# Late attention in three steps a pair on a fixed grid of FFN units, with the top-k rounds spread evenly

## The edit

In the late part the side work up to the attention is woven into the first 16 FFN units. From unit 17 on, each unit is followed by one attention step, three a pair: logits, then maxima and exponentials, then turns, so a block takes 12 units. The rounds of blocks 5 to 7 are spread by their costs over the first 36 of these units. `with_turns` gives all other attention its turns step right behind step 1, as before; the engines run step 1 (maxima, exponentials) and step 2 (turns) as separate steps.

```diff
--- before.py
+++ after.py
@@ -58,6 +58,8 @@
         FFN.append(("gate", _c + 1, 0))
     FFN += [("down", _c, _m) for _m in range(KT)]
 LAST_CHUNK = len(FF_CHUNKS) - 1
+LATE = 17
 FFN_AT = [sum(FF_CHUNKS[:c]) for c in range(len(FF_CHUNKS))]
 UNITS = 4 * (N_PROJ + N_OUT + len(FFN))
 
@@ -125,6 +127,35 @@
 
 def attend_steps(l, h, b):
     return [("attend", l, h, b, j, s) for j in range(0, PAIRS, step_pairs(l, h)) for s in range(2)]
+def with_turns(steps):
+    out = []
+    for step in steps:
+        out.append(step)
+        if step[0] == "attend" and step[2] == 0 and step[5] == 1:
+            out.append(step[:5] + (2,))
+    return out
+def late_attention(units, l):
+    todo = [r for b in range(TT + 1, NB) for r in rounds(b)]
+    last = 3 * PAIRS * (TT - 1)
+    total, spent, at_ = sum(cost(r) for r in todo), 0.0, 0
+    grid = [("attend", l, 1, b, j, s) for b in range(TT, NB) for j in range(PAIRS) for s in range(3)]
+    out = []
+    for i, unit in enumerate(units):
+        out += [unit] + grid[i:i + 1]
+        while at_ < len(todo) and spent + cost(todo[at_]) / 2 <= min(1.0, (i + 1) / last) * total:
+            spent += cost(todo[at_])
+            out.append(todo[at_])
+            at_ += 1
+        if i in (len(grid), len(grid) + 1):
+            out.append(("attend_end", l, 1, i - len(grid)))
+    return out
 
 
 def plan():
@@ -171,10 +202,7 @@
         ret = retention_steps(l, 1)
         lead = [[], [sc[0], ret[0]], [sc[1], ret[1]], sc[2:3]]
         lead += [sc[n:n + 1] + rounds(4, 2 * n - 6, 2 * n - 4) for n in range(3, 6)]
-        side = blend(sc[6:] + ret[2:], rounds(4, 6))
-        for b in range(TT, NB):
-            side += blend(attend_steps(l, 1, b), rounds(b + 1) if b + 1 < NB else [])
-        return side + [("attend_end", l, 1, s) for s in range(2)], lead
+        return blend(sc[6:] + ret[2:], rounds(4, 6)), lead
 
     def mix_and_ffn(l, h, side, lead):
 
@@ -184,7 +212,10 @@
         for n, unit in enumerate(mix[:N_OUT]):
             got += [unit] + (lead[n] if n < len(lead) else [])
         got += [("fillraw", DEPTH + l, 0)] + mix[N_OUT:] + [("fillraw", DEPTH + l, 1), ("sums", "inside")]
-        got += ffn[:1] + scales() + weave(ffn[1:], side, 0, len(ffn) - 11)
+        if h == 0:
+            got += ffn[:1] + scales() + weave(ffn[1:LATE], side) + late_attention(ffn[LATE:], l)
+        else:
+            got += ffn[:1] + scales() + weave(ffn[1:], side, 0, len(ffn) - 11)
         if (l, h) == (0, 0):
 
             for n, step in enumerate(param_steps(1)[:10]):
@@ -226,7 +257,7 @@
     out += [("sums", None), ("rstd", "final1")]
     out += [("final", 1, t) for t in range(TT + 2)]
     assert counter[0] == UNITS
-    return out
+    return with_turns(out)
 
 
 PLAN = plan()
@@ -1014,6 +1045,7 @@
                 if s == 0:
                     if not first:
                         turned_out(at_, nk if j else NK[b - 1])
+                if s != 1:
                     return
                 if j == 0 and not first:
                     row_factors(at_)
@@ -2039,7 +2072,7 @@
                                     ins.then_inc(sems[f"logits_{'cd'[r]}"], 1)
                     for g in at_.banks:
                         leave(g, "p_ready")
-                else:
+                elif s == 2:
                     for n, g in enumerate(at_.banks):
                         c = "cd"[n % 2]
                         take(g)
```

## The computation

```python
for l in range(DEPTH):                                   # x: (1, 1024, 1024), DEPTH = 2
    proj = rmsnorm(x, norm_mix[l]) @ w_in[l]
    x = x + concatenate([s5, dsa_attention, retention]) @ w_out[l]
    gate, up = split(rmsnorm(x, norm_ffn[l]) @ w_ffn_in[l], 2)   # D_FF = 2816
    x = x + (silu(gate) * up) @ w_ffn_out[l]
return rmsnorm(x, norm_final)

# dsa_attention, for each block of 128 queries, 8 heads of 64, one shared k and v
score = einsum(relu(dots), w_idx)        # then causal
_, sel = top_k(score, 256)
logits = einsum(q, k[sel]) * scale + bias[t5_bucket(dist)]
out = einsum(softmax(logits), v[sel])
```

## The kernel as it stood

| | |
|---|---|
| time, median of 3 runs | 2755.93 us (2754.32 to 2762.28) |
| profiled execution | 2759.82 us, span 2757.9 us |
| TensorE matmul busy | 2586.0 us, 94% |
| VectorE busy | 1546.3 us, 56% |
| ScalarE busy | 1017.9 us, 37% |
| GpSimd busy | 1309.6 us, 47% |
| mean granted TensorE clock | 0.97 |

### One profiled run, no edit

The page is one execution under the profiler, slowest core; times in us unless marked ns, Lnnn a source line. Parts: engine busy times, 40 slices in busy tenths (PEclk is TensorE's granted clock), DMA queues, the critical chain, the costliest instruction groups (busy, mean ns, idle before and its releaser), DMA issues. The chain is left out here.

```text
span 2757.9 us, 34637 instructions
## 1 busy us (share of the span) xinstructions
PE 2586.0 (94%) x13515; PEld 2032.9 (74%) x13515; DVE 1546.3 (56%) x2691; ACT 1017.9 (37%) x1478; POOL 1309.6 (47%) x818
## 2 busy tenths in 40 slices
PE   8887889989999999999999989998999999999998
PEld 6666666667777787777777767766777778888887
DVE  3857567688999225644331386477899942211111
ACT  5222244334344433324344412442525354322222
POOL 3332145445454474545555522443646346555654
PEclk9988999999999999999999999999999999999999
DMA  5231113122222144323322331221222215333332
GB/s 160 74 117 50 39 32 107 54 69 70 76 73 72 49 160 117 88 60 97 90 75 79 90 120 54 69 69 54 77 69 74 65 54 177 95 95 101 101 118 86
DMA packets 385665, 232.90 MB, mean 84 GB/s; under 512 B 29592, under 2 KB 371552, under 8 KB 383072
## 3 DMA queue, kind: packets, MB, share of 16 engines
q1 hardware_dynamic: 385136, 229.62, 28.0%
q10 hardware_dynamic: 368, 1.08, 0.1%
HBM read 213.88 MB, written 14.69 MB: 83 GB/s over the span
## 5 line engine op out<-in xcount | busy, mean ns | idle before, releaser
L693 POOL TENSOR_TENSOR w_lo<-w_raw,w_hi 128x1024 fp32r<-128x1024 f32 (+2 forms) x408 | 900.5, 2208 | 1299.6 <-ACT w_hi L804 1299.6
L1727 PE MATMUL psum<-h_hi,w_hi 128*128 128x512 f32 x1984 | 801.8, 404 | 23.5 <-ACT h_hi L828 7.0
L804 ACT ACTIVATE w_hi<-w_raw 128x1024 fp32r<-128x1024 f32 (+2 forms) x408 | 397.3, 974 | 1087.7 <-PE psum L1727 1048.4
L1727 PE MATMUL psum<-h_lo,w_hi 128*128 128x512 f32 x1984 | 770.3, 395 | 0.9 <-POOL h_lo L701 0.9
L1727 PE MATMUL psum<-h_hi,w_lo 128*128 128x512 f32 x1984 | 515.3, 391 | 0.0
L1727 PEld LDWEIGHTS psum<-h_hi,w_hi 128*128 128x128 f32 x1984 | 378.1, 191 | 137.3 <-issue 41.4
L1727 PEld LDWEIGHTS psum<-h_lo,w_hi 128*128 128x128 f32 x1984 | 378.3, 191 | 79.6 <-issue 2.2
L1727 PEld LDWEIGHTS psum<-h_hi,w_lo 128*128 128x128 f32 x1984 | 374.1, 189 | 76.5
L1328 DVE MAX8 top<-scores 128x8 f32<-128x512 f32 (+5 forms) x352 | 324.1, 921 | 6.5
L1330 DVE MATCH_REPLACE8 scores<-top,scores 128x512 f32<-128x512 f32 (+5 forms) x352 | 319.0, 906 | 0.0
L1727 PE MATMUL psum<-a_hi,w_hi 128*128 128x512 f32 x704 | 286.3, 407 | 18.5 <-ACT w_hi L804 8.3
(11 more groups left out here) (308 smaller groups left out, 2951.3 us busy)
## 6 DMA issues: line engine op xcount, KB each, us to landing
w_raw<-in_w_ffn_in_dram SPq DMA_DIRECT2D x176, 512.0 KB, 3.9
w_raw<-in_w_ffn_out_dram SPq DMA_DIRECT2D x96, 384.0 KB, 3.1
w_raw<-in_w_in_dram SPq DMA_DIRECT2D x68, 512.0 KB, 3.7
w_raw<-in_w_out_dram SPq DMA_DIRECT2D x32, 512.0 KB, 3.6
x_half<-xs SPq DMA_DIRECT2D x8, 1024.0 KB, 6.7
xs<-x_half SPq DMA_DIRECT2D x8, 1024.0 KB, 6.3
w_raw<-in_w_ffn_out_dram SPq DMA_DIRECT2D x32, 256.0 KB, 2.7
out_dram<-mixed SPq DMA_DIRECT2D x8, 512.0 KB, 3.6
```

Source lines behind the costliest of these rows:

```text
L693: eng.tensor_tensor(w_lo(u, n), w_raw[:, u % 3, 0:n], w_hi[:, u % 2, 0:n].bitcast(F32), ALU.subtract).then_inc(sems["weights_ready"], 1)
L804: act(w_hi[:, u % 2, 0:n], w_raw[:, u % 3, 0:n], ACTF.Copy).then_inc(sems["hi_ready"], 1)
L1727: return eng.matmul(out_, lhsT, rhs, start=start, stop=stop, skip_group_check=True)
```

## Timing with the edit

New time over old: 1.008, so slower.

The changed kernel takes 2781.92 us (2776.29 to 2783.06, 4 runs) against 2759.02 us for the kernel before (2754.32 to 2762.28, 4 runs): a ratio of 1.008, 95% interval 1.0057 to 1.0103, 22.9 us or 0.8% slower. The forecast was 2785 us, 29 us slower. Units of an FFN are numbered from 0 here, as in the code.

The account below looks back on a forecast made before the run. VectorE and TensorE nearly level in the late attentions; per layer 279 + 30 against 288 us is 21 more, less about 3 and some 3, leaving 14 to 15, about 29 for both: 2785 us, range 2755 to 2812.

Parts of the forecast that it names:

- The rounds' stretch: Part of each layer's late attention where search rounds run beside FFN units: about 288 us before, about 279 after the change.
- VectorE's work in it: VectorE's load while the rounds run, per layer: 276 us before, 272 after, because 6 units at 0.7 leave.
- The pace of the full stretch: While the rounds run in the changed kernel, VectorE would be 97 to 98% busy, so 272 us of work needs about 279.
- Six units of 5 us: FFN units moved beside block 7, where VectorE is idle: about 5 us of TensorE each, 30 us a layer on top.
- Block 7's ease: In each layer's block 7, its waits for exponentials would be given back: about 3 us.
- TensorE's running ahead: In each layer's late part, TensorE can run a unit or two ahead, which hides some 3 us more.
- the wait of turns for exponentials: TensorE's wait in the late attention, 10.2 us in 220 us; would not vanish, since maxima ahead stand in VectorE's queue.
- The strongest rival: Late attention: clumped order makes the waits; a unit between removes all, 13 us a layer, 2735 us; chance of faster 0.14.

## Review

### Why the prediction was right, and where its terms were off

**The main cause.** The late attention of each layer needs 96 search rounds (MAX8 and MATCH_REPLACE8 on VectorE) for blocks 5 to 7. The list of steps before put them beside FFN units 18 to 60 (a unit is a 128 x 512 tile, 24 or 18 matmuls), the new one beside 17 to 52, with every block on 12 units and block 7, which has no rounds beside it, holding units that could have hidden some. VectorE became the limit: from 620 to 860 us of the trace it is busy 58.1 to 58.5 us of every 60, and TensorE, which has to wait for it, 217.3 us of the 240 instead of 228.4. Two experiments show it. With the three-step order kept, but the first three blocks and the rounds on 41 units instead of 36 and block 7 on 8 instead of 12, the kernel took 2754.24 us instead of 2781.92, against 2759.75 us for the kernel before, measured beside it. And with a quarter of those rounds left out in both kernels, some 53 us of VectorE's time a layer, the changed kernel gained 78.5 us, the kernel before 27.6 us, and the changed one was the faster by 28.7 us (2703.39 against 2732.12). In both variants of the changed kernel the side work ahead of the attention stays in the first 16 units as the change put it, and the loss is gone all the same, so that part is not what costs.

**The limit and the direction.** The prediction said that the two engines are nearly level there, that fewer units beside the same rounds leave TensorE waiting, and that the units moved to block 7 come on top. That was right: 22.9 us slower, where it said 29.

**The sum.** Its terms, each for one layer:

- The rounds' stretch was to shorten by 9 us, from 288 to 279. In layer 0, from the start of block 5's first round to the end of block 7's last, it was 284.2 us before (605.0 to 889.2) and 270.6 us after (599.0 to 869.6), 13.6 us less; it also starts one unit, 6 us, earlier, so its end comes 19.6 us earlier. This was the worst-sized term. VectorE's work in it was put at 276 us before and 272 after and is 267.3 and 263.0 us: the load was taken from three windows with 57.5 us of 60 on average, and the window from 620 us with 51.96 us was left out of the mean. The pace of the full stretch, put at 97 to 98% busy, was right (97.2%).
- Six units of 5 us, 30 us, were to come on top. The last round moves from unit 60 to unit 52, so eight units lie behind it that did not before, 53 to 60: four of 24 matmuls and four of 18, 168 in all, at 60 us for 272 about 37 us (an estimate).
- The two errors partly cancel, which is luck: 37 - 19.6 is 17, where 21 was forecast. Block 7's ease and TensorE's running ahead were to give back 6 to 7 us. The measured loss is 22.9 / 2 = 11.5 us a layer, about 6 less than 17. Of these the trace of layer 0 shows 4.6: behind the last round TensorE is idle for 6.4 us before (889.2 to 1000 us) and for 1.8 us after (869.6 to 1000), where the prediction had 3 for block 7. The rest was not measured by itself.

**The waits.** The prediction said that the wait of turns for exponentials does not vanish with a unit in between. As a named line it did (12.9 us before, none after, from 560 to 1000 us of the trace), as a cost it did not: 16.0 us for the copies of the turns and 14.2 us for VectorE's additions stand in its place. With the turns put back right behind the maxima the kernel took 2779.76 us, the same within the intervals, and the same stretch has 12.0 us of waits for copies, 10.8 for exponentials and 5.7 for additions, 28.5 us against 30.2. In this kernel the delay of a full VectorE shows at whichever consumer comes first.

**The other side.** The strongest rival, that the clumped order itself makes the waits and a spread order removes them, was given 2735 us. It is wrong for this change and still partly true. As long as VectorE is full the spread order brings nothing; on 41 units the kernel is 5.5 us faster than the kernel before, though the traces do not show what brings that; with a quarter of the rounds gone the 12-unit grid is 28.7 us faster. The prediction valued the ease of an even grid at 3 us a layer in block 7; it did not ask what the grid brings once VectorE has slack, and read the waits of the kernel before as load alone. Its place of the turns is not the part that counts: with a quarter of the rounds left out, turns right behind the maxima took 2707.86 us against 2703.39, with intervals that overlap.

### What to carry to other kernels

When side work of one engine is laid out between units of another, count the second engine's work per unit in every stretch, not over the whole part. A regular grid that gives equal room to blocks with unequal side work overloads some and leaves room idle in others; while the second engine is full, units given to a last block without side work hide nothing of it. The Trainium skill (Perfetto Trace Analysis, "Optimization Strategies") says to speed up the engines that block TensorE; here the engine named by TensorE's longest wait in the late attention (5.05 us), ScalarE, had itself waited 4.88 us for VectorE, so follow a wait one engine further before acting on it.

### What the runs showed of the hardware

The granted clock of TensorE was lower in most of the windows in which it waited. From 620 to 860 us it was 0.97, 0.94, 0.94 and 1.00 in the changed kernel, where each window held 2.8 to 9.9 us without a matmul, and 1.00 in all four with a quarter of the rounds left out, where TensorE was busy 59.94 us or more of 60. A window's mean below 1 is time at 1.2 instead of 2.4 GHz. Idle time alone does not settle it: with the rounds on 41 units the window from 680 to 740 us held 5.8 us without a matmul at 1.00, and the changed kernel's from 740 to 800 us held as much at 0.94. Over the whole kernel TensorE's busy time was 2588.5 us in the changed kernel and 2563.1 us with a quarter of the rounds left out, for the same 13515 matmuls, so some 25 us of the difference (78.5 us by the medians) are in the busy time and not in waits. How much of those 25 us is the clock was not separated. Between the kernel before and the changed one busy time differs by only 2.5 us (2586.0 and 2588.5), so the clock can account for little of the measured loss. Of what the grid on 41 units wins back it can account for more: in the two FFNs with the late attentions its trace is 27.1 us shorter than that of the changed kernel, 14.6 us of it idle time of TensorE and 12.5 us busy time. That the shorter waits raised the clock there is likely and not shown.
